# Expert loop: gate on two 32-column tiles, up on the other two, 256 columns a product; interleaved in the first three iterations

### What is the reference?

```python
D_MODEL, D_EXPERT, N_EXPERTS, TOP_K = 1024, 512, 32, 2

def expert_block(args):
    xb, e = args                       # rows that were sent to expert e
    hb = jax.nn.silu(xb @ w_gate[e]) * (xb @ w_up[e])     # (rows, 512)
    return hb @ w_down[e]                                 # (rows, 1024)
...
y = out_rows[dest] * gw_s[:, None]
return jax.ops.segment_sum(y, tok_s, num_segments=n)
```

### Which lines change?

Gate and up now write one bank: gate takes 32-column tiles 0 and 1 (partitions 0 to 63), up tiles 2 and 3 (partitions 64 to 127). Each product streams 256 columns, so there are 16 of gate and 16 of up where there were 32 and 32. With `together` the products of gate and up alternate for every k, so that all four tiles are in use; without it all of gate comes first and then all of up, on two tiles each. Iterations 0, 1 and 2 use `together`; iterations 1 and 2 are for that written out ahead of the loop on TensorE alone. SiLU and the multiplication work on 64 partitions x 256 columns. The transpose becomes two products with the 64x64 identity, and `down` takes the four pieces of it in another order.

```diff
@@ -67,6 +67,9 @@
 SCATTERS = 5
 
 
+TOGETHER = 3
+
+
 FIRST_SLOT = [(2, 3, 4), (5, 0, 1), (6, 7, 2), (3, 4, 5)]
 FIRST_LOADS = [1, 1, 2, 2, 2, 2]
 
@@ -183,7 +186,8 @@
         tok = [TM[:, 8:32, :]] + [zf[:, o:o + 3072].rearrange("p (c n) -> p c n", n=P) for o in (2352, 5424)]
 
         xg = zf[:, 0:1024].rearrange("p (k s) -> p k s", s=QUAD * BLK)
-        sg, hid, hidT = [[zf[:, o + 128 * u:o + 128 * u + 128] for u in range(2)] for o in (1024, 1536, 2048)]
+        sg, hid = [[zf[0:64, o + 256 * u:o + 256 * u + 256] for u in range(2)] for o in (1024, 1536)]
+        hidT = [zf[:, 2048 + 128 * u:2176 + 128 * u] for u in range(2)]
         ys = zf[:, 2304:3328]
         oh = [zf[:, 4352 + 384 * k:4736 + 384 * k].rearrange("p (t s) -> p t s", s=QUAD * BLK) for k in range(2)]
         route = gain
@@ -1016,7 +1020,7 @@
 
                 def matrix(u, b, s):
 
-                    if isinstance(b, int):
+                    if isinstance(b, int) and b == 0:
                         k = FIRST_SLOT[u][s]
                         pe.wait_ge(m["w_in"][k], 16 * (l + 1 if k >= 6 else 1 + (u >= 2)))
                     else:
@@ -1024,19 +1028,36 @@
                         pe.wait_ge(m["w_in"][k], 32 * b + 16 * (FIRST_LOADS[k] - 1 + u // 2))
                     return slots[k]
 
-                def gate_up(u, b):
-
-                    for s, used in ((0, "gate_used"), (1, "up_used")):
-                        w = matrix(u, b, s).rearrange("p (k n c) -> p k c n", k=KT, c=4)
-                        if u == 0 and s == 0:
-                            pe.wait_ge(m["xg_dve"], b + 1)
+                def gate_up(u, b, together):
+
+                    bank = banks[2 + u % 2]
+
+                    def part(w, s, k):
+
+                        for c in range(2):
+                            r_ = BLK * (2 * s + c)
+                            last = mm(bank[r_:r_ + BLK, 0:2 * P].rearrange("p (i n) -> p i n", i=2),
+                                      xg[:, k, BLK * u:BLK * u + BLK], w[:, k, c, :, :], k == 0, k == KT - 1)
+                        return last
+
+                    wg = matrix(u, b, 0).rearrange("p (k n c i) -> p k c i n", k=KT, c=2, i=2)
+                    if together:
+                        wu = matrix(u, b, 1).rearrange("p (k n c i) -> p k c i n", k=KT, c=2, i=2)
+                    if u == 0:
+                        pe.wait_ge(m["xg_dve"], b + 1)
+                    for k in range(KT):
+                        if u == 0 and k == 4:
+                            pe.wait_ge(m["xg_act"], b + 1)
+                        gate = part(wg, 0, k)
+                        if k == KT - 1:
+                            gate.then_inc(m["gate_used"], 1)
+                        if together:
+                            up = part(wu, 1, k)
+                    if not together:
+                        wu = matrix(u, b, 1).rearrange("p (k n c i) -> p k c i n", k=KT, c=2, i=2)
                         for k in range(KT):
-                            if u == 0 and s == 0 and k == 4:
-                                pe.wait_ge(m["xg_act"], b + 1)
-                            for c in range(4):
-                                ins = mm(banks[2 * (1 - s) + u % 2][BLK * c:BLK * c + BLK, 0:P], xg[:, k, BLK * u:BLK * u + BLK],
-                                         w[:, k, c, :], k == 0, k == KT - 1)
-                        ins.then_inc(m[used], 1)
+                            up = part(wu, 1, k)
+                    up.then_inc(m["up_used"], 1)
 
                 def flip_hidden(u, b):
 
@@ -1044,7 +1065,9 @@
                     pe.wait_ge(m["hidden"], i + 1)
                     if u == 0:
                         pe.wait_ge(m["added"], SCATTERS * b + SCATTERS)
-                    flip(banks[4][:, 0:P], hid[u % 2], P).then_inc(m["flipped"], 1)
+                    for j in range(2):
+                        last = mm(banks[4][:, 64 * j:64 * j + 64], hid[u % 2][:, P * j:P * j + P], ident[:64, :64])
+                    last.then_inc(m["flipped"], 1)
 
                 def down(u, b):
 
@@ -1055,8 +1078,9 @@
                         pe.wait_ge(m["y_act"], 4 * b + u - 1)
                     bank = banks[5 + u % 2]
                     for j in range(4):
+                        at = 2 * (j % 2) + j // 2
                         for c in range(4):
-                            last = mm(bank[BLK * c:BLK * c + BLK, 0:256], hidT[u % 2][:, BLK * j:BLK * j + BLK],
+                            last = mm(bank[BLK * c:BLK * c + BLK, 0:256], hidT[u % 2][:, BLK * at:BLK * at + BLK],
                                       w[:, j, 256 * c:256 * c + 256], j == 0, j == 3)
                     last.then_inc(m["down_used"], 1)
 
@@ -1083,18 +1107,23 @@
                         E["rows_wide"].mark(mm(bank[:, 0:4 * n].rearrange("p (j n) -> p j n", j=4), ones[:n, :],
                                                diags[t][:n]))
 
-                def expert(u, b):
-                    gate_up(u, b)
+                def expert(u, b, together=False):
+                    gate_up(u, b, together)
                     flip_hidden(u, b)
                     down(u, b)
 
-                expert(0, 0)
+                expert(0, 0, True)
                 share_rows()
                 for u in range(1, QUAD):
-                    expert(u, 0)
+                    expert(u, 0, True)
                 scatter(0)
+                for b in range(1, TOGETHER):
+                    gather(b)
+                    for u in range(QUAD):
+                        expert(u, b, True)
+                    scatter(b)
                 E["blocks_ready"].wait(pe)
-                with pe.Fori(1, nblk_reg(pe)) as b:
+                with pe.Fori(TOGETHER, nblk_reg(pe)) as b:
                     gather(b)
                     for u in range(QUAD):
                         expert(u, b)
@@ -1413,7 +1442,7 @@
                     for u in range(QUAD):
                         i = 4 * b + u
                         act.wait_ge(m["gate_used"], i + 3)
-                        nc.scalar.activation(sg[u % 2], banks[2 + u % 2][:, 0:P], ACT.Silu
+                        nc.scalar.activation(sg[u % 2], banks[2 + u % 2][0:64, 0:2 * P], ACT.Silu
                                              ).then_inc(m["silu"], 1)
                         act.wait_ge(m["down_used"], i + 3)
                         if u == 0:
@@ -2141,7 +2170,7 @@
                 def hidden(u, i):
                     dve.wait_ge(m["silu"], i + 1)
                     dve.wait_ge(m["up_used"], i + 3)
-                    v.tensor_tensor(hid[u % 2], sg[u % 2], banks[u % 2][:, 0:P], ALU.mult
+                    v.tensor_tensor(hid[u % 2], sg[u % 2], banks[2 + u % 2][64:128, 0:2 * P], ALU.mult
                                     ).then_inc(m["hidden"], 1)
 
                 def hidden_T(u, i):
```

### Where does the old version spend its time?

How to read it: one execution, slowest core, us unless ns; L and a number is a source line. 1 busy time by engine, 2 the same in 40 slices (tenths; PEclk the granted TensorE clock), 3 DMA queues, 4 the chain that set the end, 5 groups by cost and what they waited for, 6 DMA issues and landing times.

```text
span 1507.5 us, 35631 instructions
## 1 busy us (share of the span) xinstructions
PE 1317.3 (87%) x15774; PEld 850.6 (56%) x15774; DVE 476.7 (32%) x1244; ACT 246.9 (16%) x632; POOL 64.4 (4%) x100
## 2 busy tenths in 40 slices
PE   8999889999897887887899978988999888798795
PEld 6655546555554554554478666556566455455453
DVE  1033445432132121221344746344222222122132
ACT  2122213111000100010322412223001001000011
POOL 2000003000000000000200100010000000000000
PEclk8999799999999999999899989999999999999998
DMA  9743135999999999999634200137999999999996
GB/s 298 143 93 113 70 119 216 376 401 427 429 428 429 427 430 428 428 429 420 176 113 138 88 4 15 45 143 316 395 403 427 430 427 430 428 428 429 427 430 254
DMA packets 53002, 454.01 MB, mean 301 GB/s; under 512 B 5552, under 2 KB 6096, under 8 KB 28352
## 3 DMA queue, kind: packets, MB, share of 16 engines
q1 hardware_dynamic: 51024, 448.35, 73.6%
q0 software_dynamic: 1904, 4.58, 1.1%
HBM read 449.55 MB, written 3.35 MB: 300 GB/s over the span
## 4 chain that ended last, share of the span: by engine, by line
PE 70%; DMA 19%; DVE 6%; issue 3%; ACT 1%; POOL 0%; DVEq 0%; SPq 0%; ACTq 0%; POOLq 0%
PE bank L325 68%; DMA W<-in_moe_w_up 18%; PE bank L328 2%; DVE zT L2149 1%; DVE zT L2144 1%; DMA conv_sb<-in_conv_state 1%; DVE zT L2154 1%; DVE HN L1449 1%; DVE HN L1469 0%; DMA X<-in_x_prompt 0%; DVE TM L1449 0%; DVE X L1449 0%; DVE W L1449 0%; DVE gain L1449 0%; DVE W L1469 0%
## 5 line engine op out<-in xcount | busy, mean ns | idle before, releaser
L325 PE MATMUL bank<-W,zT 128*32 128x128 f32 (+2 forms) x10304 | 661.1, 404 | 85.1 <-DMA W<-in_moe_w_gate 32.0
L325 PEld LDWEIGHTS bank<-W,zT 128*32 128x32 f32 (+1 forms) x10304 | 387.5, 125 | 324.7 <-DMA W<-in_moe_w_gate 42.8
L2144 DVE TENSOR_TENSOR zT<-zT,bank 128x128 f32<-128x128 f32 x64 | 18.4, 288 | 464.5 <-PE bank L325 464.5
L325 PE MATMUL bank<-W,HT 128*32 128x128 f32 (+1 forms) x768 | 136.1, 390 | 5.7 <-issue 2.6
L325 PE MATMUL bank<-HT,W 128*128 128x288 f32 x512 | 128.9, 412 | 3.1 <-ACT zT L1179 3.1
L1422 ACT COPY zT<-bank 32x256 f32<-32x256 f32 x128 | 46.7, 364 | 448.9 <-PE bank L325 447.3
L325 PEld LDWEIGHTS bank<-HT,W 128*128 128x128 f32 x512 | 97.3, 192 | 31.0 <-ACT zT L1179 3.8
L325 PE MATMUL bank<-zT,HN 128*128 128x128 f32 (+1 forms) x832 | 103.0, 283 | 1.0 <-DVE HN L1449 0.7
L325 PEld LDWEIGHTS bank<-zT,HN 128*128 128x128 f32 (+1 forms) x832 | 97.4, 195 | 8.8 <-issue 7.4
L2154 DVE COPY zT<-bank 32x256 f32<-32x256 f32 x128 | 53.3, 416 | 137.2 <-PE bank L325 135.2
L325 PEld LDWEIGHTS bank<-W,HT 128*32 128x32 f32 (+1 forms) x768 | 61.2, 139 | 59.5 <-issue 54.5
(11 more groups left out here) (276 smaller groups left out, 918.2 us busy)
## 6 DMA issues: line engine op xcount, KB each, us to landing
W<-in_moe_w_down SPq DMA_DIRECT2D x64, 2048.0 KB, 23.2
W<-in_moe_w_gate SPq DMA_DIRECT2D x62, 2048.0 KB, 21.3
W<-in_moe_w_up SPq DMA_DIRECT2D x62, 2048.0 KB, 22.6
W<-in_ab_w_in SPq DMA_DIRECT2D x8, 2048.0 KB, 14.6
W<-in_c_w_in SPq DMA_DIRECT2D x8, 2048.0 KB, 17.3
W<-in_ab_w_out SPq DMA_DIRECT2D x2, 2048.0 KB, 7.8
TM<-in_moe_w_gate SPq DMA_DIRECT2D x2, 2048.0 KB, 20.0
zT<-in_moe_w_up SPq DMA_DIRECT2D x2, 2048.0 KB, 19.0
```

Source lines behind the costliest of these rows:

```text
L325: return nc.tensor.matmul(out, lhsT, rhs, start=start, stop=stop)
L2144: v.tensor_tensor(hid[u % 2], sg[u % 2], banks[u % 2][:, 0:P], ALU.mult).then_inc(m["hidden"], 1)
```

### How fast was the old version?

| | |
|---|---|
| time, median of 3 runs | 1509.55 us (1509.17 to 1512.14) |
| the profiled execution's span | 1507.5 us |
| TensorE matmul busy (share of the span) | 1317.3 us (87%) |
| VectorE, ScalarE busy | 476.7 us (32%), 246.9 us (16%) |
| DMA queue of the hardware | 448.35 MB, 73.6% |
| chain that ended last | PE 70%, DMA 19% (18% through W<-in_moe_w_up), DVE 6% |
| multiplication of SiLU and up (L2144), copy of the transpose (L2149), SiLU (L1416), mean | 288 ns, 292 ns, 277 ns |
| expert products W,zT: records, busy | 10304, 661.1 us |
| one iteration of the loop, by the chain (508.66 to 567.43 us, from one wait for w_up in the chain to the next, four experts) | 58.8 us |

### What happened to the run time?

The edit cost 14.1% of the run time.

The changed kernel takes 1721.28 us (median of 4 runs, 1719.47 to 1725.39) where the kernel before takes 1509.36 us: a ratio of 1.1405, with a 95% interval of 1.1383 to 1.1427. It is 212 us slower. The spans of the two profiled executions, 1717.7 and 1507.5 us, differ by 210.2 us.

The account below looks back on a forecast made before the run. The prediction took DMA to bound the expert loops mostly, TensorE only early in each. Dry stretches 10.3 us plus 0.4, less 0.3 for restarts, gave 1509.6 - 10.4 = 1499.2 us, range 1495.5 to 1506.

Parts of the forecast that it names:

- The step that failed: Gate and up products: a record costs TensorE 60 ns whether 128 or 256 columns wide.
- the 3.7 us that interleaving was to save an expert: Interleaved gate and up: 64 records of 256 columns, about 3.9 us an expert where they took 7.6.
- The second step: Gate on two tiles, from iteration 3 on: 32 records of 256 columns take 3.4 us, against 3.87.
- The rival that was named: Two-tile products don't overlap: gate and up 13.7 us, iteration about 77, kernel 1690 us; chance of slower overall 0.07.
- The dry stretches of the loads: Early in each expert loop, DMA waiting for slots: should close, 2.9 + 2.4 us in layer 0, 2.8 + 2.2 in layer 1.
- the 10 us: Both expert loops: closing the dry stretches saves 10.3 us in all.
- The milder rival: Granted clock falls while TensorE idles in iterations 1 and 2, eating part of the gain; no size or own chance given.
- the loads bound the loop at 58.8 us an iteration: Expert loops: DMA is the bound most of the time, 429 GB/s, 58.8 us an iteration.
- the 0.8 us an expert: Interleaved experts: unhidden SiLU and half the partitions for SiLU, multiplication and flips give back some 0.8 us.
- 2.9 were forecast: Interleaved experts: an expert's period falls by 2.9 us, after some 0.8 us given back.

### Why was the prediction wrong?

The prediction was 1499.2 us, with a range of 1495.5 to 1506; measured were 1721.28 against 1509.36 us before.

**The main cause.** Every gate and up product reads W, the expert's weight matrix, with a step of 16 bytes, and read so a record of 256 columns holds its 32-column tile for 0.45 us, where neighbouring columns or a step of 8 bytes need about half of that. With gate on two tiles and then up on two, half of the array stands idle in those 0.45 us rounds: gate and up of an expert take 12.6 us instead of 7.56, an iteration of four experts 76 us instead of 58.8, and TensorE instead of the loads sets the pace in ten of sixteen iterations (182 us). With the products interleaved on four tiles in every iteration, and nothing else altered, the kernel took 1543.6 us; with the two-tile order kept and neighbouring columns read instead, 1505.6 us, where the kernel before took 1504.2 us in the same session.

The 76 us can be added up. Iteration 1 of layer 0 before the change has no load in its chain and took 52.9 us, from one last `down` to the next:

```profile
310.00 1.98 PE bank L325 x32
...
362.92 1.98 PE bank L325 x32
```

Four experts at 5.0 us more for gate and up and about 0.7 us more for what now stands behind them give 52.9 + 22.8 = 75.7 us, an estimate from these rows; 76.0 were measured.

**The step that failed.** The prediction said that TensorE's price goes by instructions, 60 ns a record at either width, because 64 records of 128 columns took 3.87 us and 32 of 256 columns 1.93 us. The equality was a coincidence of two kinds of read: the 128 columns were read with the 16-byte step, the 256 of `down` without. When the kernel before read neighbouring columns, the same 64 records took 1.95 us, and 64 records of 256 neighbouring columns took 3.66 us in the changed kernel: at either step the time goes by the columns. So doubling a stepped record's columns doubles its time, and the 3.7 us that interleaving was to save an expert came to nearly nothing: 7.4 to 7.5 us measured for 3.9 forecast.

**The second step has the same fault.** The time on two tiles, 3.4 us for gate, was taken from a 512-column product of the scatter, which reads neighbouring columns. For such reads it was close: 3.65 us measured. For the reads that the change has, it was half of what they take. The diff has the pattern, `(k n c)` before and `(k n c i)` after; the prediction never asked whether the rows that it drew on read with the same step.

In the Trainium skill, the page Advanced Engine Details and Errata, section SBUF Cachelines, says that on-chip memory has lines of 16 bytes and that at least two accesses must fall on a line to hide its latency. By that rule a step of 8 bytes in float32 is free and one of 16 is not, and the runs agree: 6.4 and 12.6 us for gate and up. They show the two times, not the lines of the memory.

**The rival that was named.** The prediction's way to a slower kernel gave 1690 us, with an iteration of 77 us and gate and up of 13.7 us an expert, by supposing that products on two tiles do not overlap. The size was nearly right (76.0 us, and 12.6 us for gate and up), the mechanism wrong, so the agreement is luck. The trace has two weight loads every 0.45 us with two tiles and four with four: tiles do overlap, but each stream is slow. In the Trainium skill, TensorE: Matmul & The Clock Gate, Part 3, says that products in different tiles run concurrently; the trace agrees.

**The early iterations.** The dry stretches of the loads (306 to 333 GB/s) were to close, for 10.3 us. Instead the six interleaved iterations lost 29 us: gate and up cost 7.4 us as before, SiLU, multiplication and flips are now behind them, and gate's slot is given back only with up's, so the loads ran drier (162 GB/s in one stretch). An interleaved expert took 11.1 us against 10.4; over 24 experts that makes some 17 of the 29 us, by this estimate. How the rest divides is not shown.

**The gain, had the read been cheap.** In the changed kernel with neighbouring columns an interleaved gate and up took 3.66 us, and the dry stretches did close, yet the kernel took 1505.6 against 1504.2 us, a ratio of 1.0001 (0.9986 to 1.0017). By the traces the two loops together were 6.0 us shorter, not 10.3: in layer 1, part of what was won later was lost at the start, where the loads wait for the first slot (54 GB/s in 1040 to 1050 us, against 120). Outside the loops the two traces differ by 0.5 us only: layer 0's loop starts 4.6 us later and layer 1's mixer is 4.0 us shorter, both unexplained. The kernel before itself took 1509.4 us in the first session, from which its trace is, and 1504.2 us in this one, so a difference of 5.5 us between two traces of different sessions says little. Why none of the 10 us shows in the medians stays open. The milder rival, a granted clock that falls while TensorE waits, did come about: 5.95 us for a gate and up at 0.61 against 3.66 us at 1.00. No run isolates what it cost.

**What was right.** That the loads bound the loop at 58.8 us an iteration: every kernel with cheap reads came back to it (about 59.6 us where the loads themselves ran at 421 to 424 GB/s). And the 0.8 us an expert for SiLU, the multiplication and the flips: with stepped reads an interleaved expert took 0.7 us more than before, and with neighbouring columns 7.3 us (292.35 to 299.69 us), 3.1 less than before, where 2.9 were forecast. These terms fit only for reads that the change does not make.

### What carries over to other kernels?

A matmul's time has a read behind it: before a duration is carried from one product to another, compare the step of the moving operand in bytes as well as its width, and if two widths cost the same, look for a second difference before calling it a price by instructions. In float32 a step of 8 bytes was free and one of 16 doubled the stream's time. With a slow stream it counts how many column tiles are in use: gate and up took 7.45 us on four and 12.6 us on two and then two. And TensorE's saving beside loads that run at full share is worth no more than the loads' idle time: here 3.1 us an expert in the interleaved iterations came to nothing in the kernel's time.

### What did the runs show of the hardware?

- A record of 256 float32 columns on a 32-column tile: 0.45 us with a step of 16 bytes, 0.24 us or less with a step of 4, and two separate runs of 128 columns are no dearer than one of 256 (3.65 us for 32 records on two tiles, both).
- 64 records of 128 neighbouring columns on four tiles took 1.95 us: a matmul and its weight load go out every 30 ns. With 256 columns 64 records took 3.66 us.
- Loads of 2 MB in pieces of 4 KB instead of 16 KB, for one matrix in three, brought the queue from 428 or 429 to 421 to 424 GB/s.
- TensorE's granted clock was lower where it waited more for loads: with neighbouring columns in the kernel before, a mean of 0.76 over 500 to 550 us, against 0.97 in the same window of the kernel before. The same 64 records took 3.39 us at 0.61 and 1.95 us at 1.00.
- In the changed kernel and the five made from it, the long run of products of the first mixer begins at 30.8 to 34.3 us, in the two of the old program at 25.7 and 26.7 us. The two first 2 MB loads take 8.84 us to issue where they took 4.76, as these rows of the timeline show (after, then before), and the DMA engines were busy for 0.48 of 10 to 15 us, against 0.95. 7.3 us of delay are left at layer 0's first gather in the changed kernel, 4.6 us in the one with neighbouring columns alone. Why is open; no run isolated it.

```profile
4.17 8.84 SPq L2275 DMA_DIRECT2D W<-in_ab_w_in  x2
```

```profile
4.17 4.76 SPq L2246 DMA_DIRECT2D W<-in_ab_w_in  x2
```
